# Constant products in TensorE's waits for norms, with four changes of order around them

### What does this kernel compute?

```python
# first block, layer l (the context stream hc only in layer 0)
h = rms_norm(xl, g_pre_mix[l]) * (1.0 + sc1) + sh1
y, yc = token_mixer(h, hc, ...)
xl = xl + gt1 * rms_norm(y, g_post_mix[l])
h = rms_norm(xl, g_pre_ffn[l]) * (1.0 + sc2) + sh2
xl = xl + gt2 * rms_norm(swiglu(h, w_ffn_in[l], w_ffn_out[l]), g_post_ffn[l])
# inside the mixer: norm of each head's output
o = rms_norm(o, subln_g) * (1.0 - lam_init)
y_b = o.transpose(0, 2, 1, 3).reshape(b_, l_, ATTN_W) @ w_proj
# second block, layer i
proj = rms_norm_2(x, norm_mix) @ w_in
x = x + concatenate([mix, memory_attention(...)]) @ w_out
x = x + swiglu_ffn(rms_norm_2(x, norm_ffn), w_gate_up, w_down)
```

### What was edited?

Five things change. TensorE multiplies the constants ones and ident into the eighth bank, a fixed number of times, before the transposes of the norms L1_n2, E0_n1, E0_n2, E1_n1 and E1_n2 and once more after them; nothing reads the results. Loads of modulation matrices in the layers are listed one weight chunk later. In a norm of two tiles behind a gated norm, VectorE scales both tiles before the first one's columns. The wait for the rope grid stands behind the first convolution steps instead of ahead of them. The norm of the heads is cut in three steps, and the scaling of a tile follows the squares of the next.

```diff
+    held = []
...
-        def load(self, src, shape, split=True, ring="raw", home_free=None, split_home=None):
+        def load(self, src, shape, split=True, ring="raw", home_free=None, split_home=None, later=False):
...
-                 "mods": len(in_ring["mod"]), "home_free": home_free}
-            chunks.append(c)
+                 "mods": len(in_ring["mod"]) - len(held), "home_free": home_free}
+            if later:
+                held.append(c)
+            else:
+                chunks.append(c)
+                chunks.extend(held)
+                held.clear()
...
-                if 0 <= i - 2 < n:
-                    by_rstd(dve, name, i - 2)
+                if i == 2:
+                    for k in range(n):
+                        by_rstd(dve, name, k)
...
+    WARM = {"L1_n2": (14, 2), "E0_n1": (22, 1), "E0_n2": (6, 4), "E1_n1": (6, 4), "E1_n2": (6, 4)}
+    WARM_LAST = {"L1_n2": 8, "E0_n1": 8, "E0_n2": 5, "E1_n1": 5, "E1_n2": 5}
+
+    def keep_busy(T, pe, n):
+
+        ps = T.open(("busy",), (BANKS - 1,))
+        for i in range(n):
+            ins = pe.matmul(ps[:, 0:P], ones[:, :], ident[:, :], start=True, stop=True)
+        ins.then_inc(bank_read[BANKS - 1], 1)
+
     def norm_pe(T, pe, name, tiles, lo=0, hi=None):
         for n in range(lo, len(tiles) if hi is None else hi):
+            if name in WARM and n < 2:
+                keep_busy(T, pe, WARM[name][n])
             pe.wait_ge(S(name + "_xn"), n + 1)
             transposes(T, pe, name, tiles[n], XN[:, n % 2, :])
...
-            i, w = T.load(rows(A["w_mod"][l], k, 1, sec * D, D), (1, D), split=False, ring="mod")
+            i, w = T.load(rows(A["w_mod"][l], k, 1, sec * D, D), (1, D), split=False, ring="mod", later=phase != "start")
...
             norm_pe(T, pe, L + "n2", tiles)
+            keep_busy(T, pe, WARM_LAST[L + "n2"])
             wait(pe, L + "n2", tiles)
...
-            dve.wait_ge(S("grid_loaded"), 16 * (l + 1))
             last = [0] * NCH
...
                 lambda_sums()
+            dve.wait_ge(S("grid_loaded"), 16 * (l + 1))
             for i, rope in enumerate(ROPES):
...
-            def head_norms(t):
+            def head_squares(t):
                 for o in range(2 * t, 2 * t + 2):
                     wait_read(dve, (L + "o", o))
                 dve_link(dve, dve.tensor_tensor(sq, O[:, t, :], O[:, t, :], ALU.mult))
+
+            def head_means(t):
                 dve_link(dve, dve.tensor_reduce(subs[:, 0, t, :], sq.rearrange("p (h d) -> p h d", h=HEADS), AX_X, ALU.add))
...
+
+            def head_scales(t):
                 dve.wait_ge(S(L + "o_rstd"), t + 1)
...
-            others += [[(head_norms, t)] for t in tiles]
+            for t in tiles:
+                others += [[(head_scales, t - 1)] * (t > 0) + [(head_squares, t)], [(head_means, t)]]
+            others.append([(head_scales, tiles[-1])])
...
             norm_pe(T, pe, L + "n1", N1_TILES[e], 0, 2)
+            keep_busy(T, pe, WARM_LAST[L + "n1"])
             norm2_wait(pe, L + "n1", [0, 1])
```

### Where does the old version spend its time?

How to read it: one execution, slowest core, us unless ns; L and a number is a source line. 1 busy time by engine, 2 the same in 40 slices (tenths; PEclk the granted TensorE clock), 3 DMA queues, 4 the chain that set the end, 5 groups by cost and what they waited for, 6 DMA issues and landing times. The chain is left out here.

```text
span 2301.4 us, 32565 instructions
## 1 busy us (share of the span) xinstructions
PE 2187.0 (95%) x12954; PEld 1866.4 (81%) x12954; DVE 1428.6 (62%) x2094; ACT 887.3 (39%) x1389; POOL 176.6 (8%) x251
## 2 busy tenths in 40 slices
PE   5999999999999999998999898999899999998998
PEld 3777667778888887788886897997788898897996
DVE  3487584754467756237957666864686565565664
ACT  3222373332342222235327445443545443344443
POOL 3412000000000000004310000000100000000000
PEclk8999999999999999999999999999989999999999
DMA  7544302333335566235421564766633566543663
GB/s 265 155 138 131 113 1 60 92 96 92 110 108 176 166 187 213 87 107 150 121 65 39 143 180 145 233 207 199 163 111 94 166 189 188 151 129 101 187 198 120
DMA packets 428651, 320.78 MB, mean 139 GB/s; under 512 B 25925, under 2 KB 379702, under 8 KB 428502
## 3 DMA queue, kind: packets, MB, share of 16 engines
q1 hardware_dynamic: 425408, 310.52, 45.1%
q0 software_dynamic: 2656, 8.03, 1.1%
q10 hardware_dynamic: 438, 0.17, 0.0%
HBM read 317.62 MB, written 1.05 MB: 138 GB/s over the span
## 5 line engine op out<-in xcount | busy, mean ns | idle before, releaser
L309 DVE TENSOR_TENSOR split<-raw,split 128x1024 fp32r<-128x1024 f32 x500 | 597.5, 1200 | 493.2 <-ACT split L306 488.5
L320 PE MATMUL PS<-HH,split 128*128 128x256 f32 (+1 forms) x2552 | 826.4, 324 | 39.2 <-DVE split L309 17.2
L321 PE MATMUL PS<-HL,split 128*128 128x256 f32 (+1 forms) x2552 | 811.8, 318 | 0.0
L322 PE MATMUL PS<-HH,split 128*128 128x256 f32 (+1 forms) x2552 | 811.2, 318 | 0.0
L306 ACT ACTIVATE split<-raw 128x1024 fp32r<-128x1024 f32 x500 | 506.8, 1026 | 457.4 <-PE PS L322 388.4
L320 PEld LDWEIGHTS PS<-HH,split 128*128 128x128 f32 x2552 | 488.4, 191 | 87.7 <-DVE split L309 21.3
L321 PEld LDWEIGHTS PS<-HL,split 128*128 128x128 f32 x2552 | 488.3, 191 | 35.9 <-issue 0.7
L322 PEld LDWEIGHTS PS<-HH,split 128*128 128x128 f32 x2552 | 487.7, 191 | 36.2
L320 PE MATMUL PS<-split,UH 128*128 128x512 f32 x416 | 167.4, 402 | 1.4 <-DVE split L309 1.4
L322 PE MATMUL PS<-split,UL 128*128 128x512 f32 x416 | 164.9, 396 | 0.0
L321 PE MATMUL PS<-split,UH 128*128 128x512 f32 x416 | 164.9, 396 | 0.0
(11 more groups left out here) (296 smaller groups left out, 2559.5 us busy)
## 6 DMA issues: line engine op xcount, KB each, us to landing
raw<-in_w_in_dram SPq DMA_DIRECT2D x120, 512.0 KB, 4.2
raw<-in_w_ffn_in_dram SPq DMA_DIRECT2D x88, 512.0 KB, 5.0
raw<-in_l_w_gate_up_dram SPq DMA_DIRECT2D x88, 512.0 KB, 3.9
G<-in_w_mod_dram SPq DMA_DIRECT2D x82, 512.0 KB, 4.1
raw<-in_w_ffn_out_dram SPq DMA_DIRECT2D x44, 512.0 KB, 3.5
raw<-in_l_w_down_dram SPq DMA_DIRECT2D x44, 512.0 KB, 4.6
raw<-in_l_w_in_dram SPq DMA_DIRECT2D x28, 512.0 KB, 4.0
raw<-in_w_attn_out_dram SPq DMA_DIRECT2D x16, 512.0 KB, 4.1
```

What stands on the lines that cost most here:

```text
L309: eng.tensor_tensor(c["low"], c["raw"], c["high"].bitcast(F32), ALU.subtract).then_inc(low_done, 1)
L320: pe.matmul(out, a[0], b[0], start=first, stop=False)
L321: pe.matmul(out, a[0], b[1], start=False, stop=False)
L322: return pe.matmul(out, a[1], b[0], start=False, stop=last)
```

### What were the times without the change?

| what | before |
|---|---|
| time, median of 3 (lowest to highest) | 2310.68 us (2307.33 to 2313.96) |
| the profiled execution: its time, its span | 2303.22 us, 2301.4 us |
| mean granted TensorE clock | 0.977 |
| TensorE busy | 2187.0 us (95%) |
| VectorE busy | 1428.6 us (62%) |
| ScalarE busy | 887.3 us (39%) |
| GpSimd busy | 176.6 us (8%) |
| DMA, mean | 139 GB/s |

### What happened to the run time?

The kernel now needs 1.0% less time.

| | before | after |
|---|---|---|
| time, median (lowest to highest) | 2310.73 us (2307.33 to 2313.96, 4 runs) | 2285.95 us (2282.89 to 2290.41, 4 runs) |
| ratio of the runs, 95% interval | | 0.9895 (0.9882 to 0.9908) |
| span of the profiled execution | 2301.4 us | 2282.9 us |
| mean granted TensorE clock | 0.977 | 0.986 |
| TensorE busy | 2187.0 us (95%) | 2198.4 us (96%) |

The two traces differ by 18.5 us only; what is known of the rest stands under the last experiment.

The account below looks back on a forecast made before the run. TensorE was taken to bound the kernel (95% busy), except at the seams. Gains of 7 + 2.5 + 1 + 2 + 1 = 13.5 us off 2310.7 gave 2297 us, range 2288 to 2307.

Parts of the forecast that it names:

- the head norms: Pipelining them aims at TensorE's 2.2 us wait for the turned heads and the low clock behind it: about 2 us.
- the constants: At five norm seams, constant products fill TensorE's waits and give back half the low-clock time, 1.3 to 1.7 us each: about 7 us.
- The overrun of the 22 products: After the block border, the 22 probably outlast their wait by 1 to 3 us, eating that seam's gain.
- The first layer: There the cut head-norm steps use all sixteen slots, which may cost what pipelining gains.
- The held loads: Modulation loads behind the next weight chunk give at most the 1.8 us wait on a split, say 1 us.
- The rope grid: At the second layer's start, waiting later for its DMA frees 2 us, and perhaps 0.7 us of clock.
- the two scalings: Taking both norm scalings ahead of the first tile's columns brings the second tile forward by about 1 us.
- The other side: Slow constants outlast every wait, delaying transposes some 2 us a seam; late head norms cost 2 us: 2318 us; slower, chance 0.04.

Follow-up runs that it names:

- the last experiment: Only the later wait for the rope grid and the scaling of both tiles at once, on the kernel before: 2308.24 us, ratio 0.9995.

### Why was the prediction wrong?

The main cause of the 24.3 us is that TensorE hardly drops to its lower clock (1.2 GHz) around the five norms any more: the constant products alone took the time at that clock from 44 to 3 us and made the kernel 12.0 us faster (8.5 to 15.5), and with one product in place of each group it was 2.1 us, not told apart from none. The second cause is VectorE's head norms: cut in steps alone, they gave 7.9 us (4.6 to 11.1). The direction was forecast rightly; 13.5 us were forecast, and the time of 2285.95 us fell below the range's 2288. Two steps failed most: the head norms were priced by the wrong wait (5.9 us too low), and the constants by too short a stretch at the lower clock (5.0 us too low).

- **The constants, forecast 7 us: mechanism right, size too small.** The failed step was to price only the stretches in which the first real products ran slowly, about 1.5 us at each norm, and to cut the sum for the overrun. Over the whole surroundings of the five norms the lower level held for 44 us before and 3 us with the constants, so it reached the transposes too: at the last norm eight of them took 1.97 us before and 1.09 us after. The 17.4 us of waits to be filled were also those of four norms only; the fifth's 6.5 us stood in another row. The Trainium skill gives, on "TensorE: Matmul & The Clock Gate" under "Terms", a penalty of the throttled time times the missing share of the clock. By that rule 41 us less would be an estimated 20 us; the run measured 12.0 us. TensorE was busy in 30 of the 44 us and in the 3 us that were left; half of the difference of 27 us is an estimated 13.5 us, inside the interval.
- **The overrun of the 22 products behind the block border: right in the main.** They outlasted their wait by 3.1 us (1 to 3 were forecast), and it ate most of that norm's gain: by ScalarE's evictions of PSUM 0.9 us were left.
- **The head norms, forecast 2 us: the wrong wait.** The forecast aimed at TensorE's 2.2 us wait for the turned heads and the low clock behind it. Both stayed, 2.0 us and a granted 0.69 for 0.66. What went was 6.9 us of waiting for weight splits, one branch earlier (1200 to 1330 us): VectorE stood 5.9 us on a tile's head norm, 1.8 us of it for GpSimd's root, with the splits behind it. The clock there also rose from 0.83 to 1.00 over 20 us. The forecast rested on no row of that branch, where TensorE waited 9.8 us for splits. The first layer, which might have cost what it gains, gained 2.2 us and then lost 1.1 us at its turned heads. With each tile's head norm in one piece that no longer waits for the root the kernel was 10.9 us faster (7.4 to 14.1), so the steps need not be three.
- **The held loads, forecast 1 us, bounded by a wait of 1.8 us.** The wait went, and the loads alone gave 4.4 us (0.9 to 7.9, which still holds the forecast). What looks too low is the bound: it was taken from one profile, in which the clock stayed full behind the wait, and it left out the clock; in the five other kernels with the old order of loads the wait was 1.8 to 3.2 us, and behind it the granted clock was 0.83 over 10 us, against 1.00 with the held loads. From 64 to 128 us these were 3.6 to 5.0 us faster than those five.
- **The rope grid, forecast 2.5 us: given back.** VectorE split 2 us earlier, as forecast, but TensorE then ran out of weights, as ScalarE waited 5.1 us for the DMA of the next: one wait of TensorE of 5.1 us became two of 5.5 us in sum, and the clock still fell, to 0.68 over 5 us. The forecast did not ask what the earlier splits would meet. With the two scalings, forecast 1 us and seen as 0.9 us in the trace, the part measured 1.2 us (-3.0 to 5.3), which does not rule out the forecast.
- **The other side**, constants delaying the transposes at every norm for 2318 us, did not occur: at the last norm six products, twelve records of the trace, took 1.50 us where TensorE had waited 2.11 us.

### What carries over to other kernels?

At a wait of TensorE, count the time at the lower clock over the whole surroundings, transposes included, and take half of the part in which TensorE is busy as the gain; constants that outlast the wait give most of it away. Read such waits and clocks from several profiles, as one can be a lucky one. When an engine's steps are cut and interleaved, look for whoever waits behind the engine in its queue, not only for the consumer of what the steps compute. And before pricing an earlier start, look at what the next load is waiting for.

### What did the runs show of the hardware?

The granted clock also fell where TensorE's records show no idle time. Of the kernel before, from 750 to 770 us:

```profile
750.00:760.00 10.00, 10.00 (x45) 8.03 (x44) 8.79 (x9) 2.51 (x3) 0.00 (x0) 1.00 0.63 179
760.00:770.00 10.00, 10.00 (x55) 8.64 (x54) 4.44 (x7) 1.06 (x1) 0.00 (x0) 0.83 0.57 179
```

The timeline shows what stood there, 32 products of one column each, which sum up a modulation:

```profile
760.84 3.63 PE L878 MATMUL PS<-ones,XN 128*128 128x1 f32 x32
```

The products behind them took 0.63 us each from 765.63 to 768.61 us, and 0.40 us later on. The kernel after showed 0.66 in its window from 760 to 770 us. In all eight profiled executions, of before, of after and of the six experiments, the clock fell in this feed-forward, for 10 to 20 us in sum, and each time during such products of one column or shortly behind them. Not each group of them brought a fall, and no run varies them. Such falls move a single profile by some microseconds, as much as a part of this change is worth.
